# A seventh home for expert matrices in a scratch buffer, gates and activations in other scratch, and reciprocal columns as weights in the second attention

**Trace summary.** One profiled execution on the slowest core, in us unless ns is written; L12 is line 12 of the kernel. 1 busy time (PEld: TensorE's weight loads), 2 busy tenths in 40 slices (PEclk: granted clock), 3 DMA queues, 4 the chain that ended last, 5 costly groups with the idle time before them and its releaser, 6 DMA issues.

```text
span 899.4 us, 13457 instructions
## 1 busy us (share of the span) xinstructions
PE 887.7 (99%) x5562; PEld 502.7 (56%) x5562; DVE 386.4 (43%) x814; ACT 213.6 (24%) x468; POOL 172.2 (19%) x160
## 2 busy tenths in 40 slices
PE   9999999999999989999999999999999999999998
PEld 5588875455565543333333333344688888866553
DVE  2764543357764346310310310048635542354456
ACT  2211213345544310010110110115201111643420
POOL 3212220000002044140230200033201303191000
PEclk9999999999999999999999999999999999999999
DMA  9945559124010738999999999961382102700002
GB/s 329 326 113 188 188 181 391 60 94 188 1 47 9 271 125 331 405 413 429 423 420 428 420 430 426 401 239 47 110 163 96 51 24 68 249 11 1 2 1 93
DMA packets 54830, 184.28 MB, mean 205 GB/s; under 512 B 15049, under 2 KB 15717, under 8 KB 48497
## 3 DMA queue, kind: packets, MB, share of 16 engines
q1 hardware_dynamic: 46368, 162.41, 48.0%
q0 software_dynamic: 4912, 14.18, 4.3%
q10 hardware_dynamic: 3488, 6.82, 2.0%
HBM read 168.70 MB, written 16.79 MB: 206 GB/s over the span
## 4 chain that ended last, share of the span: by engine, by line
PE 90%; DVE 3%; DMA 2%; ACT 2%; POOL 1%; issue 1%; SPq 0%; DVEq 0%; ACTq 0%; POOLq 0%
PE psum L981 20%; PE psum L1185 18%; PE psum L1206 9%; PE psum L1083 6%; PE psum L885 6%; PE psum L1031 4%; PE psum L1008 4%; PE psum L1457 3%; PE psum L1337 2%; PE psum L1299 2%; PE psum L1045 2%; PE psum L1062 2%; PE psum L1406 2%; PE psum L1110 2%; PE psum L944 1%
## 5 line engine op out<-in xcount | busy, mean ns | idle before, releaser
L1185 PE MATMUL psum<-ring,buf_a 128*32 128x512 f32 x1536 | 166.4, 592 | 1.6 <-issue 1.6
L1185 PEld LDWEIGHTS psum<-ring,buf_a 128*32 128x32 f32 x1536 | 51.6, 110 | 112.8 <-issue 112.8
L1206 PE MATMUL psum<-ring,buf_c 128*32 128x512 f32 x768 | 84.1, 593 | 0.0
L2718 POOL DMA_INDIRECT buf_b<-xq_d,o_sb x48 | 52.6, 1096 | 157.5 <-DVE buf_a L2300 125.1
L2649 POOL TENSOR_TENSOR qk_st<-qk_st,half 128x8 f32<-128x8 f32 x26 | 43.6, 1677 | 160.2 <-DVE qk_st L2384 74.5
L2325 DVE TENSOR_TENSOR buf_c<-buf_c,psum 128x512 f32<-128x512 f32 x12 | 13.1, 1093 | 141.0 <-PE psum L1185 141.0
L981 PE MATMUL psum<-ring,buf_a 128*128 128x256 f32 x320 | 70.9, 380 | 0.0
L981 PE MATMUL psum<-ring,buf_b 128*128 128x256 f32 x288 | 64.8, 380 | 0.0
L981 PEld LDWEIGHTS psum<-ring,buf_a 128*128 128x128 f32 x320 | 60.1, 190 | 8.2 <-issue 0.4
L1948 DVE TENSOR_TENSOR s_buf<-s_buf,psum 128x512 f32<-128x512 f32 x52 | 35.3, 685 | 61.2 <-PE psum L981 58.7
L981 PEld LDWEIGHTS psum<-ring,buf_b 128*128 128x128 f32 x288 | 53.9, 190 | 7.5 <-issue 0.6
(11 more groups left out here) (319 smaller groups left out, 1229.9 us busy)
## 6 DMA issues: line engine op xcount, KB each, us to landing
ring<-in_moe_w_gate SPq DMA_DIRECT2D x16, 2048.0 KB, 13.7
ring<-in_moe_w_up SPq DMA_DIRECT2D x16, 2048.0 KB, 14.8
ring<-in_moe_w_down SPq DMA_DIRECT2D x16, 2048.0 KB, 13.9
ring<-in_w_in SPq DMA_DIRECT2D x7, 2048.0 KB, 12.5
ring<-in_w_ada SPq DMA_DIRECT2D x6, 2048.0 KB, 9.8
ring<-in_da_w_in SPq DMA_DIRECT2D x5, 2048.0 KB, 14.4
y_d<-ring POOLq DMA_DIRECT2D x1, 5632.0 KB, 22.0
y_d<-buf_b ACTq DMA_DIRECT2D x11, 512.0 KB, 11.5
```

Of the source, the lines that this page charges most:

```text
L1185: last = mm(buf("mm", n)[rows, :], x_part[:, j, k, :], slot(moe_load(q, m, r))[:, k, :], start=(k == 0), stop=(k == KD - 1))
L1206: last = mm(buf("sc", n)[rows, m, :], hidT[:, s % 3, f * P + SUB * j:f * P + SUB * (j + 1)], slot(moe_load(q, 2, r), FC)[:, f, m * CH:(m + ...
L2718: pool.indirect_dma_start(out=xg[:, s % 2, j * 256:(j + 1) * 256], out_offset=None, in_=xn_quarters, in_offset=bass.IndirectOffsetOnAxis(a ...
```

**Old kernel.**

| | before |
|---|---|
| time, median of 3 | 901.18 us (900.95 to 901.24) |
| profiled execution | 901.18 us, span 899.4 us |
| TensorE busy | 887.7 us, 99% |
| VectorE busy | 386.4 us, 43% |
| ScalarE busy | 213.6 us, 24% |
| GpSimd busy | 172.2 us, 19% |
| products of gate and up, L1185 | 166.4 us in 1536 instructions |
| products of down, L1206 | 84.1 us in 768 instructions |
| moved by DMA | 184.28 MB, mean 205 GB/s |

**Computes.**

```python
def hier_moe(x, w_group, b_group, w_router, b_router, w_gate, w_up, w_down):
    ...
    for g in range(N_GROUPS):
        e = slice(g * EXPERTS_PER_GROUP, (g + 1) * EXPERTS_PER_GROUP)
        h = jax.nn.silu(jnp.einsum('nd,edf->nef', xt, w_gate[e])) * jnp.einsum('nd,edf->nef', xt, w_up[e])
        h = h * combine[:, g, :, None].astype(h.dtype)
        y = y + jnp.einsum('nef,efd->nd', h, w_down[e])
    return y.reshape(B, T, D)
...
def _neighbourhood_attention(q, k, v, kc, vc, rel_bias):
    ...
    p = jax.nn.softmax(jnp.concatenate([s_loc, s_ctx], axis=-1), axis=-1).astype(v.dtype)
    n_loc = wr * GRID_W
    o = (jnp.einsum('bhrqk,brkhd->brqhd', p[..., :n_loc], v_rows)
         + jnp.einsum('bhrqk,bkhd->brqhd', p[..., n_loc:], vc))
    return o.reshape(b, l, NA_WIDTH)
```

**Patch.** The expert matrices get seven homes in turn: the six ring slots and `buf_c`. Load i waits for the products with load i - 7; load 6 waits for the stores and the transposes of the normed rows in `buf_c`. The order of the first loads changes. `sg`, `hid` and `hidT` move to parts of `buf_d`, `s_buf` and `pT`; ScalarE waits for the last picks before it writes the third gate. In the second attention the reciprocal column of each head, broadcast to 64 columns, is the weight, and the identity moves through it, in 8 matmuls of 128 columns where 2 of 512 were; the diagonals are gone, and with them VectorE's wait for `mix_ready`.

```diff
@@ -61,7 +61,9 @@
 
 
 SLOTS = 6
-W_IN, W_OUT, W_MOE = 0, (6, 9), 10
+W_IN, W_OUT = 0, (6, 9)
+MOE_HOMES = [4, 5, 0, 1, 2, 3, SLOTS]
+LANDED_BEFORE = [2, 1, 1, 2, 1, 1, 0]
 FIRST_PARTS = [(0, 2), (2, 4), (4, 8)]
 
 
@@ -193,11 +195,11 @@
     return q, (4 * p + j) // PASSES
 
 
-FIRST_LOADS = [(0, 0), (1, 0), (0, 1), (0, 2), (0, 3), (1, 1)]
+FIRST_LOADS = [(0, 0), (1, 0), (0, 1), (1, 2), (0, 3), (1, 1), (0, 2)]
 
 
 def moe_load(q, m, r):
-    return W_MOE + (FIRST_LOADS.index((m, r)) if (q, m, r) < (1, 0, 0) and (m, r) in FIRST_LOADS else 12 * q + 4 * m + r)
+    return FIRST_LOADS.index((m, r)) if (q, m, r) < (1, 0, 0) and (m, r) in FIRST_LOADS else 12 * q + 4 * m + r
 
 
 PROJ2 = ([("ck", t) for t in range(CT)]
@@ -378,15 +380,14 @@
     xsT = buf_a[:, :].rearrange("p (f n) -> p f n", f=4)
     xg = buf_b[:, 0:2048].rearrange("p (b d) -> p b d", b=2)
     y_sb = buf_b[:, 2048:4096].rearrange("p (b d) -> p b d", b=2)
-    sg = buf_c[:, 0:1536].rearrange("p (b f) -> p b f", b=3)
-    hidT = buf_c[:, 1536:3072].rearrange("p (b f) -> p b f", b=3)
-    hid = buf_c[:, 3072:4096].rearrange("p (b f) -> p b f", b=2)
+    sg = [buf_d[:, 1024:1536], buf_d[:, 1536:2048], s_buf[:, 1, 0, :]]
+    hidT = [s_buf[:, 1, 1, :], s_buf[:, 0, 0, :], s_buf[:, 0, 1, :]]
+    hid = [pT[:, 0, :], pT[:, 1, :]]
     yg = [buf_c[:, 0:1024], buf_c[:, 3072:4096], buf_d[:, 1024:2048], s_buf[:, 1].rearrange("p a n -> p (a n)")]
     y_last = buf_a[:, 3072:4096]
 
     probs_T = [pT, pd]
     gate_diag = o_sb[:].rearrange("p (k n) -> p k n", k=KD)
-    rden_diag = o_sb[:].rearrange("p (h g n) -> p h g n", h=2, g=4)
     q2T = buf_c[:, 0:2048].rearrange("p (g n) -> p g n", g=4)
     k2T = buf_c[:, 2048:4096].rearrange("p (g n) -> p g n", g=4)
     cx = buf_d[:, 0:2048].rearrange("p (t d) -> p t d", t=CT)
@@ -544,7 +545,7 @@
     sc_out = count["sc"]
 
 
-    slot_of, loads = {}, [10, 9, 9, 10, 9, 9]
+    slot_of, loads = {}, [9, 8, 8, 9, 8, 8]
     for name, i in (("k", 4), ("v", 5), ("q", 0), ("f_in", 4), ("na_gate", 5), ("f_gate", 0),
                     ("dft_cos", 4), ("dft_sin", 4), ("w_four", 5), ("w_out0", 0), ("w_out1", 4)):
         loads[i] += 1
...
@@ -682,6 +683,17 @@
     gate_done = sem("gate_done")
     u_ready = sem("u_ready")
 
+    def moe_home(i):
+
+        home = MOE_HOMES[i % len(MOE_HOMES)]
+        return home, 16 * (LANDED_BEFORE[home] + i // len(MOE_HOMES) + 1)
+
+    def moe_weights(i, k):
+
+        home, _ = moe_home(i)
+        w = ring[:, home, :] if home < SLOTS else buf_c[:]
+        return w.rearrange("p (k n) -> p k n", k=k)
+
     def spill_count(eng):
 
 
@@ -777,7 +789,7 @@
             sp.dma_start(xq_d[t * P:(t + 1) * P, :], xs2[:, t, :]).then_inc(xq_stored, 16)
 
         order = sorted(((q, m, r) for q in range(QUADS) for m in range(3) for r in range(4)), key=lambda e: moe_load(*e))
-        for i in [0, 1, 4, 2, 5, 3, *range(SLOTS, len(order))]:
+        for i in [0, 1, 4, 2, 5, 6, 3, *range(len(MOE_HOMES), len(order))]:
             q, m, r = order[i]
             if i == 2:
                 filled(sp, "sc", turn["sc", "scores", TT * HEADS - 1])
@@ -787,14 +799,19 @@
                 filled(sp, "mm", turn["mm", "proj", 6 * TT - 2 + i])
             elif i == 4:
                 sp.wait_ge(y_zeroed, 16)
+            elif i == 6:
+                store_rows(TT - 1)
+                for b in range(2):
+                    filled(sp, "tp", turn["tp", "xT2_last", b])
+                sp.wait_ge(xq_stored, TT * 16)
             elif i == 3:
-                store_rows(TT - 1)
                 filled(sp, "sc", turn["sc", "cv"])
             elif i in (2, 5):
                 filled(sp, "mm", turn["mm", "w_out", 2 * TT - (2 if i == 2 else 1)])
             else:
-                used(*order[i - SLOTS])
-            load(moe_load(q, m, r), matrix(m, 4 * q + r), FC if m == 2 else KD)
+                used(*order[i - len(MOE_HOMES)])
+            home, _ = moe_home(i)
+            sp.dma_start(moe_weights(i, FC if m == 2 else KD), matrix(m, 4 * q + r)).then_inc(w_landed[home], 16)
             if i == 2:
                 for t in range(TT - 1):
                     store_rows(t)
@@ -872,10 +889,14 @@
     def _(pe):
         mm, transpose = nc.tensor.matmul, nc.tensor.transpose
 
-        def landed(i, more=0):
-
-            others = 1 if i >= SLOTS and i % SLOTS in (1, 2) else 0
-            pe.wait_ge(w_landed[i % SLOTS], more * 16 + 16 * (i // SLOTS + 1 - others))
+        def landed(i):
+
+            pe.wait_ge(w_landed[i % SLOTS], 16 * (i // SLOTS + 1))
+
+        def landed_matrix(i):
+
+            home, landings = moe_home(i)
+            pe.wait_ge(w_landed[home], landings)
 
         def slot(i, k=KD):
             return ring[:, i % SLOTS, :].rearrange("p (k n) -> p k n", k=k)
@@ -1178,11 +1199,11 @@
             tiles = [moe_tile(s, j) for j in range(4)]
             x_part = xsT[:, s % 4, :].rearrange("p (j k n) -> p j k n", j=4, k=KD)
             for q, r in (tiles[0], tiles[3]):
-                landed(moe_load(q, m, r))
+                landed_matrix(moe_load(q, m, r))
             for k in range(KD):
                 for j, (q, r) in enumerate(tiles):
                     rows = slice(SUB * j, SUB * (j + 1))
-                    last = mm(buf("mm", n)[rows, :], x_part[:, j, k, :], slot(moe_load(q, m, r))[:, k, :],
+                    last = mm(buf("mm", n)[rows, :], x_part[:, j, k, :], moe_weights(moe_load(q, m, r), KD)[:, k, :],
                               start=(k == 0), stop=(k == KD - 1))
             fill(last, "mm", n)
 
@@ -1190,7 +1211,7 @@
             drained(pe, "mm", turn["mm", "up", s])
             n = turn["tp", "hid", s]
             claim(pe, "tp", n)
-            transposes(n, [hid[:, s % 2, g * P:(g + 1) * P] for g in range(FC)])
+            transposes(n, [hid[s % 2][:, g * P:(g + 1) * P] for g in range(FC)])
 
         def down(s):
             n = turn["sc", "down", s]
@@ -1198,13 +1219,13 @@
             drained(pe, "tp", turn["tp", "hid", s])
             tiles = [moe_tile(s, j) for j in range(4)]
             for q, r in (tiles[0], tiles[3]):
-                landed(moe_load(q, 2, r))
+                landed_matrix(moe_load(q, 2, r))
             for m in range(2):
                 for f in range(FC):
                     for j, (q, r) in enumerate(tiles):
                         rows = slice(SUB * j, SUB * (j + 1))
-                        last = mm(buf("sc", n)[rows, m, :], hidT[:, s % 3, f * P + SUB * j:f * P + SUB * (j + 1)],
-                                  slot(moe_load(q, 2, r), FC)[:, f, m * CH:(m + 1) * CH],
+                        last = mm(buf("sc", n)[rows, m, :], hidT[s % 3][:, f * P + SUB * j:f * P + SUB * (j + 1)],
+                                  moe_weights(moe_load(q, 2, r), FC)[:, f, m * CH:(m + 1) * CH],
                                   start=(f == 0), stop=(f == FC - 1))
             fill(last, "sc", n)
 
...
@@ -1445,9 +1466,10 @@
                     n = turn["tp", "rden_T", m]
                     pe.wait_ge(rden_ready, m + 1)
                     claim(pe, "tp", n)
-                    for hh in range(2):
-                        last = mm(buf("tp", n)[hh * DH:(hh + 1) * DH, :], ones[:, 0:DH],
-                                  o_sb[:, hh * 512:(hh + 1) * 512], start=True, stop=True)
+                    for g in range(4):
+                        for hh in range(2):
+                            last = mm(buf("tp", n)[hh * DH:(hh + 1) * DH, g * P:(g + 1) * P],
+                                      rden[:, m % 2, 2 * g + hh:2 * g + hh + 1].to_broadcast([P, DH]), ident[:], start=True, stop=True)
                     fill(last, "tp", n)
 
         def out_seventh(left, right, bank):
@@ -1677,12 +1699,14 @@
                 filled(act, "mm", n)
                 if s >= PASSES:
                     drained(act, "mm", turn["mm", "up", s - PASSES])
-                ins = S.activation(sg[:, s % 3, :], buf("mm", n), ACT.Silu)
+                if s == 2:
+                    act.wait_ge(last_ready, 2 * TT)
+                ins = S.activation(sg[s % 3], buf("mm", n), ACT.Silu)
                 drain(ins, "mm", n)
             elif name == "hid":
                 n = turn["tp", "hid", s]
                 filled(act, "tp", n)
-                drain(S.copy(hidT[:, s % 3, :], buf("tp", n)), "tp", n)
+                drain(S.copy(hidT[s % 3], buf("tp", n)), "tp", n)
             elif name == "down":
                 y_copy(s)
             elif name == "last_T":
...
@@ -2322,7 +2346,7 @@
                 filled(dve, "mm", n)
                 if s >= 2:
                     filled(dve, "tp", turn["tp", "hid", s - 2])
-                drain(V.tensor_tensor(hid[:, s % 2, :].rearrange("p (k q) -> p q k", k=FC), by_row(sg[:, s % 3, :]),
+                drain(V.tensor_tensor(hid[s % 2].rearrange("p (k q) -> p q k", k=FC), by_row(sg[s % 3]),
                                       by_row(buf("mm", n)), ALU.mult), "mm", n)
 
 
...
@@ -2566,12 +2590,7 @@
```

(19 more changed lines are left out.)

**Outcome.** The kernel now needs 0.82% more time.

| | before | after |
|---|---|---|
| time, median | 901.07 us (900.89 to 901.24, 4 runs) | 908.66 us (907.90 to 909.74, 4 runs) |
| ratio to before | | 1.0082 (95% interval 1.0069 to 1.0096) |
| span of the profiled execution | 899.4 us | 907.1 us |
| PE busy | 887.7 us | 889.4 us |

A forecast was written before the change was run, and what follows sets the result against it. It took TensorE to bound the kernel where the change acts. Gains of 0.6 us (diagonals) and 0.2 (spread), with 0 for the seventh home and moved scratch, made 0.8: from 901.2 to 900.4 us, range 898.8 to 901.9.

The forecast's parts named there:

- The DMA engines are full there, but they feed an engine that is already full: Expert stage: TensorE's products follow without a gap, 107.5 ns each, and PE is never shown waiting for a matrix.
- It removes no product and no wait, so I count 0 for it: Expert stage: a seventh home lets one matrix land earlier but saves TensorE nothing; 0 us.
- the first load of the seventh home meets idle DMA engines and is gone before the rows are gathered: Before the expert stage: issued soon after 305 us, DMA at 2 and 3 GB/s, gone before the gather from 323.5.
- moved scratch costs nothing: Gates and activations: moving them changes addresses, not sizes; 0 us.
- the diagonals' leaving gives 0.6 us once, at the first query tile: Attention two: VectorE's 1.45 us diagonal product leaves; on the path only at the first query tile, about 0.6 us gained.
- the spread in 16 short instructions is as short or shorter, 0.2 us in all: Attention two: 16 instructions take 0.88 us against 0.9; 0 to 0.1 us gained each, at most 0.4; 0.2 entered.
- The rival named: Gather 1.5 us later, spread twice its 0.9 us four times (3.6 us): 905.5 us; 0.10 for slower by over 0.2%.

**Why the prediction was wrong.**

The main cause of the 7.6 us is a load that blocks the others behind it in SyncE's queue, at a point where the DMA engines have no slack to make good what they lose. The new list of first loads puts the third up matrix where the third gate matrix was, fourth. Load 10 (a down matrix of the first quad), which inherits its home, therefore waited until 373.8 us and not until about 359. The queue is served in order, so three loads that were free to go stood behind it, the longest wait of the queue for a gate or up product grew from 8.3 to 21.0 us, and the DMA engines moved 18, 3 and 26 GB/s from 360 to 375 us where they had moved 356, 426 and 426. Three runs show it; the kernel before took 901.4 us beside them. With the old order put back and all else of the change kept, the kernel took 900.58 us. With the changed order, but loads 11, 13 and 12 issued ahead of load 10, it took 900.82 us. With the wait of load 10 for the third up product added to the kernel before, and nothing else, it took 909.68 us.

The Trainium skill, "DMA: Bandwidth & Descriptors", section "Anatomy of one DMA — SWDGE (gpsimd) path", has it that an engine that moves data never waits on a semaphore; the sequencer that issues the DMA does the waiting, ahead of dispatch. This trace agrees: the 21.0 us are a wait of SyncE's queue, and the DMA engines show a share of 0.01 to 0.13 meanwhile.

**"The DMA engines are full there, but they feed an engine that is already full": this step failed.** From the absence of a wait on TensorE it was concluded that the supply had room. It had none. A quad takes TensorE 63.97 us (447.71 to 511.68, from the first product of one long down row to that of the next quad), and in that time it uses 12 matrices of 2048 KB, 25.2 MB. This is what the DMA engines did in the kernel before in just that stretch: first the window, whose last two figures are the DMA share and GB/s, then the queue that carries the matrices (packets, MB, share).

```profile
447.71:511.68 63.97, 63.97 (x589) 19.67 (x588) 12.96 (x9) 6.59 (x10) 13.35 (x13) 1.00 1.01 424
q1 hardware_dynamic: 1681, 24.53, 90.4%
```

At a share of 1.01 they moved 27.15 MB, 24.5 MB of them matrices and 2.5 MB rows gathered and stored. That is 0.6 MB less of matrices than the quad uses, so the stage also drew on what had been loaded ahead. Both engines are at their limit at once, and what the DMA engines lose can't be made good within the stage. The size fits: from 360 to 375 us they moved 6.0 MB before and 0.2 after; 5.8 MB at 425 GB/s are 13.7 us. The early seventh load had put one matrix, 2.1 MB or 4.9 us, ahead. The difference, an estimate from these rates, is 8.7 us, and the stage lost 8.3. In the kernel before with the wait added, which has no such lead, 2.4 MB were moved where 6.0 had been, 3.7 MB or 8.7 us, and its stage ended 8.2 us late. The Trainium skill, "DMA: Bandwidth & Descriptors", section "Specifications", gives a ceiling of 435 GB/s for the fabric. By that, the 424 GB/s of this window leave next to nothing to catch up with, and the traces agree: from 400 to 560 us the kernel before and the changed kernel both moved 425 GB/s, though the changed one was behind.

**"It removes no product and no wait, so I count 0 for it": the 0 was right for the seventh home by itself and wrong for the edit of the loads.** With the home and the old order the kernel took 900.58 us, and the kernel before with the attention edit alone 900.84 us. But the sum has no term for the new order of the first loads, which stands in the same edit; that missing term measured about 8 us, from 900.58 us with the old order to 908.66 us with the new one. The list says more than which matrix lies where. It also says which product each later load waits for, and the prediction didn't follow this through. Taken through the list, load 10 waits for the third up product; the trace of before has that product end at 373.8 us, with the gate product that load 10 used to wait for done at 359.

**That the first load of the seventh home meets idle DMA engines and is gone before the rows are gathered**: right in the main. It was issued at 312.53 us, later than "soon after 305", as SyncE's queue stood 7.8 us for the store of the normed rows. It was gone by 320 us (the DMA share from 320 to 325 us is 0.00), and the first gate product started at 331.75 us, against 331.67.

**That moved scratch costs nothing**: right, as far as can be measured: 900.58 us with all of it.

**That the diagonals' leaving gives 0.6 us once, at the first query tile**: the mechanism was right, the size 0.5 us: with the attention edit alone TensorE's spread starts 0.53 us after the scores' last products start, where it was 1.06. **That the spread in 16 short instructions is as short or shorter, 0.2 us in all**: it takes 0.93 us where 0.90 had been, so the gain of 0.2 was 0. The rival named, a spread of twice its length and a delayed gather at 905.5 us, lay on the side of the measured time by luck, as neither of the two happened.

The sum had no term for the clock either. The 3.85 us gap at 401 us was followed by groups at half the granted clock (0.50 in the windows from 402 to 404 us), which started 1.3 us late in sum. In the kernel before with the wait added a gap of 4.04 us up to 401.66 us was followed by the same (1.00 to 402.5 us, then 0.50 from 403 to 406 us), while behind the later gaps of 1.37 and 0.79 us in the changed kernel the granted clock stayed 1.00. Loads went on landing meanwhile, so these 1.3 us needn't come on top of the 8.7 us that the missing matrices account for; no run separates the two. The Trainium skill, "TensorE: Matmul & The Clock Gate", section "What's actually happening", says that an idle array is gated to half its 2.4 GHz. The windows agree as to the level; in the second of these kernels the products had started again about 1 us before the granted clock fell.

**What to carry to other kernels.**

Where a ring of buffers is refilled by one in-order queue, the order of the loads is also the order of the waits: for each load, write down which product frees its buffer and when it ends, and look for a load that waits longer than the ones behind it. A share of DMA near 1.0 beside a full TensorE can mean two limits at once, and not one and slack: set the bytes that a stage uses against the bytes that were moved in its time. Where the two are equal, what the DMA engines lose while they run dry comes back as waits, less what is loaded ahead, here 23 us and more behind the dry stretch and at products whose own work hadn't changed. A buffer more gained nothing that could be measured here: 900.58 us with it, 900.84 without.

**What else the runs showed of the hardware.**

The ring's loads of 2048 KB landed after a median of 13.2 to 14.3 us with seven homes and the old order, and after 21.6 to 23.7 us with the same homes in the changed kernel, where five loads had gone out at nearly one time and TensorE had caught up with the supply; the rate from 400 to 560 us, 425 GB/s, was the same. The longer time from issue to landing was a mark of the lost lead and not of a slower transfer.

The kernel with six homes stands near the edge. In the profiled execution of the attention edit alone, the slowest of its ten (902.47 us, the others 900.64 to 901.29), TensorE waited 1.4 us in two pieces for up matrices, and its stage ended at 591.40 us where that of before ended at 589.53. This fits the 0.6 MB by which a quad uses more matrices than land in its time. No such wait is in the two traces of seven homes without the blocked queue; whether the seventh home makes them rarer was not settled by 10 runs of each.
